# Decays from fetched rows of running sums in the recurrent mixer of a two-block network

### What does this kernel compute?

```python
gc = jnp.cumsum(g, axis=-1)
decay = jnp.exp(jnp.where(incl, gc[..., :, None] - gc[..., None, :], -jnp.inf))   # GDN
A = jnp.where(strict, beta[..., :, None] * kk * decay, 0.0)
qk = jnp.einsum('bnhid,bnhjd->bnhij', q, k) * decay
...
cs = jnp.cumsum(dt * A.reshape(G, Hg), axis=2)                                    # SSD
Lmat = jnp.exp(jnp.where(incl, cs[:, :, :, None] - cs[:, :, None, :], -jnp.inf))
y_intra = jnp.einsum('bnijgh,bnjghp->bnighp', cb[..., None] * Lmat, xdt)
```

### What does the change do?

Running sums, not log decays, are now kept in `m.scal["g"]`. Their transposed rows go to a second array in memory (`sum_rows`); a broadcast row of it is fetched for each chain, and ScalarE computes relu(own sum - fetched sum) in place, chunk by chunk, then exp of its negative. The GpSimd triangles and the TensorE products for the decays are gone in both stages. In `gdn` the decays of the next pair are made inside the inversion of the pair before, in a second buffer; tiles are projected in the order keys, values, gates, queries, the slabs of the next pair are fetched before the broadcast rows, query scores come one tile later, and VectorE masks and negates in turn and inverts lanes before it weighs the query scores. In `ssd` more PSUM banks are used, the tiles no longer wait for the convolutions in the same places, and the second group's tokens have buffers of their own and come ahead of the first group's last outputs.

```diff
-GDN_ORDER = (2, 3, 4, 5, 0, 1, 6, 7)
+GDN_ORDER = (2, 3, 4, 5, 6, 7, 0, 1)
+GDN_BANKS = (0, 1, 2, 3, 2, 3, 0, 1)
...                                                  gdn_heads, SP
+            def row_sums(p):
+                sp.wait_ge(summed, p + 1)
+                for i, (d, hh) in enumerate(chains):
+                    row = d * NG + 2 * p + hh
+                    sp.dma_start(flat(decs[p % 2][:, i, :, :]), m.sum_rows[row:row + 1, :].to_broadcast([P, T]))\
+                        .then_inc(sums_in, 16)
...
+                for s in (4 * p + 2, 4 * p + 3):
+                    fetch(s)
+                if p == 0:
+                    rows_to_memory()
+                row_sums(p)
+                for s in (4 * p + 4, 4 * p + 5):
+                    fetch(s)
                 row_keys(p)
                 row_decays(p)
...                                                  gdn_heads, POOL
-                pool.wait_ge(summed, p + 1)
-                for i, (d, hh) in enumerate(chains):
-                    pool.tensor_tensor(gu[:, i, :, :], upto[d].unsqueeze(1).to_broadcast([P, NT, P]),
-                                       wide(scal("g", p, d, hh)), ALU.mult).then_inc(laid_g, 1)
...                                                  gdn_heads, PE
                 if at >= 6:
-                    pe.wait_ge(v_out, 7 * (2 * p + at - 5))
+                    pe.wait_ge(steps, 28 * p + 14)
                 elif at >= 4:
-                    pe.wait_ge(steps, 28 * p + 14)
+                    pe.wait_ge(v_out, 7 * (2 * p + at - 3))
...
-                for i, (d, hh) in enumerate(chains):
-                    pe.wait_ge(laid_g, 4 * p + i + 1)
-                    pe.matmul(m.ps[:, 4 + i, :], after[d], flat(gu[:, i, :, :]), start=True, stop=True)\
-                        .then_inc(decays, 1)
...
-                        if at == 0 and p:
+                        if at == 1 and p:
                             query_scores(p - 1)
-                        if at == 1 and p >= 2:
+                        if at == 4 and p >= 2:
                             out(p - 2)
...                                                  gdn_heads, ACT, inverse(q)
+                    if l == 4 and q + 1 < pairs:
+                        falls(q + 1)
+                    if l == 5 and q + 1 < pairs:
+                        decays(q + 1)
...
+            def falls(p):
+                act.wait_ge(sums_in, 16 * 4 * (p + 1))
+                for i, (d, hh) in enumerate(chains):
+                    for t in range(NT):
+                        here = decs[p % 2][:, i, t, :]
+                        ins = act.activation(here, here, ACT.Relu, scale=-1.0,
+                                             bias=m.scal["g"][:, t, d, 2 * p + hh:2 * p + hh + 1])
+                    ins.then_inc(lowered, 1)
+
+            def decays(p):
                 for i in range(4):
-                    act.wait_ge(decays, 4 * p + i + 1)
-                    act.activation(flat(dec[:, i, :, :]), m.ps[:, 4 + i, :], ACT.Exp).then_inc(decayed, 1)
+                    act.wait_ge(lowered, 4 * p + i + 1)
+                    here = flat(decs[p % 2][:, i, :, :])
+                    act.activation(here, here, ACT.Exp, scale=-1.0).then_inc(decayed, 1)
...                                                  gdn_heads, DVE
                 if p:
                     invert_lanes(p - 1)
+                    weigh_scores(p - 1)
...                                                  ssd_groups, SP
+            def row_sums(g, j):
+                if j >= 2:
+                    sp.wait_ge(y_done, 4 * g + j - 1)
+                elif g:
+                    sp.wait_ge(projected, len(order))
+                else:
+                    sp.wait_ge(fresh, 6)
+                rows(g, j, m.sum_rows, score[g], sums_in[g])
...                                                  ssd_groups, PE
             tokens(0)
             tiles(0)
             fresh_states(0)
             tiles(1)
-            for n in range(4):
-                decay(0, n)
-            for j in range(1, 5):
-                for n in range(4 * j, 4 * j + 4) if j < 4 else ():
-                    decay(0, n)
-                if j < 4:
-                    tiles(j + 1)
-                outputs(0, j - 1)
-            decay(1, 0)
-            decay(1, 1)
+            tiles(2)
+            outputs(0, 0)
+            tiles(3)
+            outputs(0, 1)
+            tiles(4)
+            outputs(0, 2)
             tokens(1)
-            decay(1, 2)
-            decay(1, 3)
+            outputs(0, 3)
             fresh_states(1)
+            outputs(1, 0)
             sums(0)
-            for j in range(1, 5):
-                for n in range(4 * j, 4 * j + 4) if j < 4 else ():
-                    decay(1, n)
-                outputs(1, j - 1)
+            for i in range(1, 4):
+                outputs(1, i)
             sums(1)
...                                                  ssd_groups, ACT
+            def decays(g, j):
+                act.wait_ge(sums_in[g][j % 2], 16 * 4 * (j // 2 + 1))
+                for n in range(4 * j, 4 * j + 4):
+                    _, hh, d = combos[n]
+                    head = GH + 8 * g + 2 * j + hh
+                    for t in range(NT):
+                        here = score[g][:, n % 8, tok(t)]
+                        ins = act.activation(here, here, ACT.Relu, scale=-1.0, bias=m.scal["g"][:, t, d, head:head + 1])
+                    ins.then_inc(lowered, 1)
+                for n in range(4 * j, 4 * j + 4):
+                    act.wait_ge(lowered, 16 * g + n + 1)
+                    here = score[g][:, n % 8, :]
+                    act.activation(here, here, ACT.Exp, scale=-1.0).then_inc(decayed, 1)
```

More of the change, by code:

```diff
@@ L806, in row_keys, with fetch @@
                         .then_inc(kb_in, 16)
+            def fetch(s):
+                p, i = divmod(s, 4)
+                src = io["w_gdn"][4 * p + order[2 * i] // 2] if p < pairs else \
+                    io["w_ssd"][ssd_order[2 * (s - 4 * pairs)] // 2]
+                sp.wait_ge(projected, 2 * s - 2)
+                sp.dma_start(slab(s).rearrange("p k n -> p (k n)"), src).then_inc(landed[s % 2], 16)
             for p in range(pairs):
@@ L823, in _ @@
             sp.dma_start(m.cols, io["ssd_cols"][0]).then_inc(cols_in, 16)
[L824 to L828, removed]
+            for s in range(4 * pairs + 2, 4 * pairs + len(ssd_order) // 2):
+                fetch(s)
         @block.gpsimd
@@ L880, in decays_by_row @@
                 pe.wait_ge(scal_exped, 4)
-                for t in range(NT):
-                    ins = pe.transpose(m.ps[0:2 * NG, 5, tok(t)], all_heads["from_start"][:, t, :], m.ident)
-                ins.then_inc(rows_turned, 1)
+                for bank, name in ((5, "from_start"), (6, "g")):
+                    for t in range(NT):
+                        ins = pe.transpose(m.ps[0:2 * NG, bank, tok(t)], all_heads[name][:, t, :], m.ident)
+                    ins.then_inc(rows_turned, 1)
             def tile(p, at):
@@ L1127, in project @@
                         act.wait_ge(silued, 8 * p + 2)
-                        if p:
-                            act.wait_ge(decays, 4 * p)
                         for hh in range(2):
-                            act.activation(flat(k_sq[:, hh, :, :]), c[:, 2 + hh, :], ACT.Square)\
+                            act.activation(flat(decs[p % 2][:, hh, :, :]), c[:, 2 + hh, :], ACT.Square)\
                                 .then_inc(squared, 1)
+                for n in range(2):
+                    act.wait_ge(projected, 8 * p + 5 + n)
+                    act.activation(m.mixed[:, 2 * p + n, :], m.ps[:, 2 + n, :], ACT.Silu).then_inc(silued, 1)
+                act.wait_ge(shifted, p + 1)
+                act.activation(k_rows, k_rows, ACT.Sqrt).then_inc(rooted, 1)
                 if p:
@@ L1135, in project @@
                 for n in range(2):
-                    act.wait_ge(projected, 8 * p + 5 + n)
+                    act.wait_ge(projected, 8 * p + 7 + n)
                     act.activation(q_raw[:, n, :], m.ps[:, n, :], ACT.Copy).then_inc(q_raw_in, 1)
[L1138 to L1142, removed]
                 act.wait_ge(keys_turned, p + 1)
@@ L1278, in conv_keys @@
                     dve.wait_ge(kb_done, 4 * p)
-                convolve(dve, m, [m.ps[:, place[n] % 4, :] for n in two], [c[:, n, :] for n in two],
-                         [m.cols[:, 8 * n:8 * n + 8] for n in two], projected, [8 * p + place[n] + 1 for n in two],
+                convolve(dve, m, [m.ps[:, GDN_BANKS[place[n]], :] for n in two],
+                         [c[:, n, :] for n in two], [m.cols[:, 8 * n:8 * n + 8] for n in two], projected, [8 * p + place[n] + 1 for n in two],
                          steps, 28 * p)
@@ L1395, in tokens @@
                     dve.scalar_tensor_tensor(flat(nT[:, i, :, :]), m.ps[:, i, :], -1.0,
```

(96 more changed lines are left out.)

101 lines of the change are left out of this document (40 added, 61 removed).

### What does the profiler show before the change?

How to read it: one execution, slowest core, us unless ns; L and a number is a source line. 1 busy time by engine, 2 the same in 40 slices (tenths; PEclk the granted TensorE clock), 3 DMA queues, 4 the chain that set the end, 5 groups by cost and what they waited for, 6 DMA issues and landing times. The chain is left out here.

```text
span 3584.1 us, 38772 instructions
## 1 busy us (share of the span) xinstructions
PE 3285.1 (92%) x15384; PEld 2383.8 (67%) x15384; DVE 1702.6 (48%) x2476; ACT 1051.1 (29%) x1487; POOL 301.9 (8%) x241
## 2 busy tenths in 40 slices
PE   6899999787988889999988899999999998899997
PEld 3476575445743378887745688887888774478886
DVE  3757877566320064423266544424442445644433
ACT  3333331132300143222135433223221323633222
POOL 3302200021100020001020000001000102010001
PEclk8999999999989999999988999999999998999998
DMA  2210110212269922222110132222222210022221
GB/s 91 72 48 25 70 49 35 71 59 106 105 246 420 382 81 95 94 101 110 39 50 1 59 119 94 94 82 106 94 99 89 106 59 6 4 106 102 94 96 57
DMA packets 60144, 342.01 MB, mean 95 GB/s; under 512 B 8112, under 2 KB 8624, under 8 KB 22640
## 3 DMA queue, kind: packets, MB, share of 16 engines
q1 hardware_dynamic: 60016, 340.25, 25.6%
HBM read 336.95 MB, written 2.23 MB: 95 GB/s over the span
## 5 line engine op out<-in xcount | busy, mean ns | idle before, releaser
L469 PE MATMUL psum<-next_x_hi,next_w_hi 128*128 128x512 f32 x1408 | 553.7, 393 | 20.2 <-PEq L68 18.4
L469 PE MATMUL psum<-next_x_lo,next_w_hi 128*128 128x512 f32 x1408 | 551.0, 391 | 0.0
L469 PE MATMUL psum<-next_x_hi,next_w_lo 128*128 128x512 f32 x1408 | 550.5, 391 | 0.0
L399 DVE TENSOR_TENSOR next_w_lo<-next_raw,next_w_hi 128x2048 fp32r<-128x2048 f32 x128 | 293.4, 2292 | 454.9 <-ACT next_w_hi L361 454.9
L361 ACT ACTIVATE next_w_hi<-next_raw 128x2048 fp32r<-128x2048 f32 x128 | 245.2, 1916 | 568.7 <-PE psum L469 548.9
L105 PE MATMUL psum<-mix_normed,mix_ring 128*128 128x512 f32 x832 | 369.1, 602 | 16.4 <-DVE recurrences_work L687 11.2
L469 PEld LDWEIGHTS psum<-next_x_hi,next_w_hi 128*128 128x128 f32 x1408 | 266.2, 189 | 78.8 <-issue 20.9
L469 PEld LDWEIGHTS psum<-next_x_lo,next_w_hi 128*128 128x128 f32 x1408 | 266.5, 189 | 56.3 <-issue 1.0
L469 PEld LDWEIGHTS psum<-next_x_hi,next_w_lo 128*128 128x128 f32 x1408 | 266.4, 189 | 55.5
L105 PEld LDWEIGHTS psum<-mix_normed,mix_ring 128*128 128x128 f32 x832 | 158.4, 193 | 214.5 <-issue 208.6
L469 PE MATMUL psum<-ffn_hid_hi,next_w_hi 128*128 (+1 forms) x704 | 273.9, 389 | 0.0
(11 more groups left out here) (512 smaller groups left out, 5477.0 us busy)
## 6 DMA issues: line engine op xcount, KB each, us to landing
next_raw<-w_ffn SPq DMA_DIRECT2D x128, 1024.0 KB, 4.9
mix_ring<-w_experts SPq DMA_DIRECT2D x48, 1024.0 KB, 13.6
mix_ring<-w_mix SPq DMA_DIRECT2D x32, 1024.0 KB, 7.3
experts_slabs<-w_experts SPq DMA_DIRECT2D x23, 1024.0 KB, 14.2
mix_normed<-w_experts SPq DMA_DIRECT2D x22, 1024.0 KB, 14.0
mix_ring<-w_gdn SPq DMA_DIRECT2D x16, 1024.0 KB, 5.8
mix_ring<-w_ssd SPq DMA_DIRECT2D x10, 1024.0 KB, 5.2
mix_ring<-decay_rows SPq DMA_DIRECT2D x32, 256.0 KB, 4.7
```

What stands on the lines that cost most here:

```text
L399: dve.tensor_tensor(w_lo[:, at(q), :], raw[:, at(q), :], w_hi[:, at(q), :].bitcast(F32), ALU.subtract)\
L469: ins = pe.matmul(out, wp[:, at(q), w], xp, start=start and a == 0, stop=stop and a == 2)
```

### What were the times without the change?

| | us |
|---|---|
| median of 3 runs | 3582.78 |
| the profiled execution's own time | 3585.84 |
| its span in the profile | 3584.1 |
| PE (TensorE) busy | 3285.1 (92%) |
| DVE (VectorE) busy | 1702.6 (48%) |
| ACT (ScalarE) busy | 1051.1 (29%) |
| POOL (GpSimd) busy | 301.9 (8%) |

### What was expected?

The prediction took TensorE to bound the kernel where the change acts; of 49.5 us of work and up to about 35 us of waits it counted 15 us in the first stage and 24 us in the second, giving 3544 us, range 3522 to 3570.

### Faster or slower?

Run time went down by 1.5%.

The changed kernel takes 3523.74 us (median of 3 runs, 3520.47 to 3529.41) against 3582.78 us before: a ratio of 0.985, 95% interval 0.9826 to 0.9874, 59 us less (45 to 62 by the interval). The forecast was 39 us less; the measured time lies in the stated range, near its lower end.

The account below looks back on a forecast made before the run.

Parts of the forecast that it names:

- TensorE sets the pace: Where the change acts, TensorE bounds the time: projections alone busy 369.1 us, with only short idle time before its groups.
- the products' 49.5 us: Decay products taken off TensorE in both stages: 14.8 us in the first and 34.7 us in the second.
- The waits that the new order aims at: TensorE's waits: 11.2 us for convolutions, 4.4 for slabs, 4.2 ahead of query scores; all waits up to about 35 us.
- ScalarE's small activations: Four per decay matrix on ScalarE, 0.27 us each for 128 columns, about 52 us for all 192; hidden in first stage.
- The first stage, 15 us expected: First-stage gain counted as 15 us, with ScalarE's activations hidden inside the inversion but VectorE's chain limiting it.
- VectorE's chain: First stage: VectorE's masking, inverting, convolving and laying blocks take nearly as long as TensorE's projections.
- The second stage, 24 us expected: Second-stage gain counted as 24 us: first group hides the rows behind projections, second group's last two steps give some back.
- 10 us lost at the last steps: Second group's last two steps: step end, row landing (4.7 us), ScalarE and VectorE work precede the output, costing some 10 us.
- The sum: Gains of both stages together: about 39 us, 1.1%, giving 3544 us.

### Why the kernel got faster, and where the prediction was right and wrong

**The main cause.** (The first stage is that of the gated delta heads, the second that of the state space heads.) The time falls because the new order, with more PSUM banks and slabs fetched earlier, keeps TensorE, VectorE and ScalarE from waiting for each other; taking the decay products off TensorE is only a part of it, and by itself it brings nothing that is clear of noise. Fetched rows in the old order took 3570.6 us, 5.2 us under the kernel before and not clear of zero (ratio 0.9976 to 1.0011). The new order with all 48 products put back, their results unread, took 3539.5 us, 38.1 us under it. The rest of the 59 us, some 16 to 21 us, is what the missing products are worth once the order is new; that part is the less certain one, as one of the four runs with the products put back took 3520.9 us, no longer than the changed kernel. In the second stage the old order with fetched rows left TensorE idle for 59.5 us and the new one for 34.9 us, and the same work took it 141.4 us in the old order and 133.6 us in the new, at a granted clock of 0.84 and 0.89.

**"TensorE sets the pace": this step failed.** The prediction took short waits ahead of TensorE's groups for a sign that its work sets the time, and counted the products' 49.5 us as gain less losses. With the products of the kernel before cut to one column, so that TensorE's work on them fell from 49.5 to 16.0 us, the kernel took 3580.0 us, against 3577.6 us for the kernel before taken beside it; with the whole chain of triangles, products and waits left out, 3566.1 against 3575.8 us. The products had stood in time in which TensorE would have waited: in the second stage, without them and in the old order, it waited 20 to 24 us for convolutions to free its two PSUM banks (2.6 us before). In a middle pair of the first stage, with fetched rows in the old order, it waited 3.8 us for a slab, about the 3.7 us that a pair's products had taken. And where TensorE waited more, its granted clock was lower and its other work took longer: with the thin products the second stage shed 22.9 us of them, but TensorE was idle for 15.2 us more and its other work took 10.3 us more, at a granted clock of 0.85 where it had been 0.92. The prediction had neither of these two in its sum. A short wait shows what is left to wait for after the work ahead of it, not that this work sets the time.

The Trainium skill, "Perfetto Trace Analysis", section Identifying the Most-Contended Engine, says that the share of time in which matmuls are busy does not show how close TensorE is to its peak, and names the floating point work done and the share of weight loads instead. The trace agrees: in the second stage before the change TensorE shows as busy for 165.1 of 202.5 us, but its weight loads for 85.7 us (42%), less than VectorE's 137.2 us (68%), and cutting the products there gained nothing.

**The waits that the new order aims at.** Named, at up to 35 us of 84, but taken for something that adds to the products' time; the products' time shows only where these waits are gone. Going back to two banks for the tiles of the second stage cost 25.5 us, with 20.2 us of waiting for convolutions; fetching the next pair's slabs behind the waiting rows cost 11.5 us (14.3 us of the first stage in the profile). Both need the rest of the order: fetched rows with the four banks and the early slabs, but VectorE and ScalarE in the old order, took 3571.3 us. The waits moved on: in the second stage TensorE waited 35.8 us for scores, while VectorE waited 22.7 us for ScalarE's decays, which stood in ScalarE's line behind activations that themselves waited for VectorE's convolutions. In the changed kernel that wait is 2.4 us in the first group.

The Trainium skill, "Perfetto Trace Analysis", section Optimization Strategy, says that a gap that keeps coming back on the engine that should be saturated can mean that PSUM or SBUF has no room for the next tile. The trace agrees: with two banks there are three such waits ahead of the projections, the longest 8.9 us, and with four more banks none.

**ScalarE's small activations: right in kind, a little small in size.** Estimated at 0.27 us each, they come every 0.30 us. That they hide in the first stage held: no engine waited for the exponentials made from them there.

**The first stage, 15 us expected.** Measured 21.5 us, and 10.2 us of it before the first middle pair begins (at 255.0 us before and 244.8 us after); which item of the change gave these was not separated. The prediction held that not all of the products' time would show there because VectorE's chain is nearly as long as TensorE's projections. That something other than the products sets a pair's length is borne out in the old order: a middle pair took 128.4 us before, 128.4 us with the products cut to one column, 128.7 us with fetched rows and 128.5 us with the early slabs added to that, against 124.7 us in the changed kernel. That this is VectorE's chain is not shown: VectorE was busy for 98.0 of the 128.4 us, and what TensorE waited for changed from run to run.

**The second stage, 24 us expected after 10 us lost at the last steps.** Measured 34.0 us. The loss is there in size, 10.9 and 1.3 us of waiting ahead of the last two outputs, but not for the reason given: with those rows fetched before an output had to end, and the decays of the first of these steps ready 15 us sooner, the time did not move (3520.8 us). By the trace it is VectorE, busy almost without a gap from 774 to 796 us with the first group's normalisation and then with the scores, that sets the last outputs; no run moved that work to test it.

**The sum.** That the time fell in the range is in good part luck. The terms were counted for TensorE's shed work, which alone gains nothing here, and the new order happened to gain half as much again as forecast: 39 us forecast, 59 us measured, of which 55.5 us lie in the two changed stages of the profile.

**What stays open.** Which single step of VectorE's and ScalarE's order is needed beside banks and slabs was not separated, nor how much of 38 us could be had with decays still made by products: these held the banks that the new order gives to the tiles. How much of the lost or gained time is the granted clock and how much the waiting that went with it was read from the profiles, not varied by itself.

### What carries over to other kernels?

Before counting an engine's removed work as gain, ask what that engine would do in the freed time: follow the next wait ahead (a bank, a slab behind a blocked transfer, another engine's line) and see when that could end. Cutting the work to one column with all waits kept is a cheap test of whether it sets the time, and putting dead work back into the changed kernel is its counterpart; the granted clock belongs beside both, as it moved with the waits here. Where engines work in step, removing work, freeing buffers and reordering may pay only together, as here; single parts measured alone can each look worthless.

### What did the runs show of the hardware?

Less work on TensorE came with a lower granted clock where the work turned into waiting, and its other work then took longer. Over the second stage the mean granted clock was 0.92 of full speed (2.4 GHz) before, 0.84 to 0.85 in the kernels with thin or no products that had two banks or the old order, 0.89 in the changed kernel and 0.95 in that with the products put back. TensorE's work other than the decay products took 130.4 us, 138.0 to 141.4 us, 133.6 us and 127.7 us in these. Activations of 128 columns, 387 ns long each, follow each other every 0.30 us, so their length overstates what a series of them costs by some 30%.
